# Modulation rows through TensorE in four 32-column tiles, and modulated tokens by wide instructions, in a fused two-block kernel on eight cores

### What is the reference?

```python
shift, scale, gate = ada_params(c, ada_w[i], ada_b[i])          # silu(c) @ ada_w[i] + ada_b[i], three vectors of 1024
shift_c, scale_c, gate_c = ada_params(c_ctx, ada_w[i], ada_b[i])
h  = modulate(x, norm_g[i], shift, scale)                       # rms_norm(x) * norm_g * (1 + scale) + shift, 1024 tokens
hc = modulate(ctx, norm_g[i], shift_c, scale_c)                 # 256 context tokens
kc, vc = split_kv(hc @ w_in[:, K0:G0], k_norm)
q, k, v = split_qkv(h @ w_in, q_norm, k_norm)                   # q and k: norm by heads of 64, then axial rope
o = diff_attention(q, concat(kc, k), concat(vc, v), lam)
y = even_output(...)                                            # layer 0; layer 1 is a short convolution, then a pooling block with an FFN
x = x + gate * y
```

### What does the change do?

The "rest" rows no longer go through ScalarE and GpSimd. A copy of the conditioning vector, each value repeated 32 times, is the stationary operand; the four chunks of one k are moved through TensorE in full fp32, 512 columns at a time, each into its own 32 partitions of PSUM (two banks, accumulated over k). This stands in the middle of key tiles 2 to 9, one k each. ScalarE copies the two banks to SBUF before the stage "fq", 8 transposes turn them (before: 32), and VectorE copies one column of each group of 32 (before: 8 reductions). The two banks held the spread norms of the tokens, which ScalarE now copies to SBUF first. Those two banks are also the ones the queries are computed in, so the queries wait for the copy.

The tokens are modulated in place: VectorE multiplies half a tile (512 columns) by the norms in one instruction, ScalarE applies gain and shift in 8 instructions a tile and rounds by half tiles, VectorE subtracts by half tiles; the tile is handed over in halves, not quarters.

```diff
-QUARTERS = 4
 POOL_ORDER = (0, 1, 3, 2)
 SUMMED_HERE = 4
+QUAD = 32
+REST_PARTS = 4
...
+        cond_wide = sb(ctx, "cond_wide", [P, KT, QUAD])
...
-            hT_full = sb(st, "hT_full", [P, KT, P])
...
-                if i < 4:
-                    sp.wait_ge(sem("ada_scaled"), ADA0 + i + 1)
-                else:
-                    sp.wait_ge(sem("ada_added"), i - 3)
+                sp.wait_ge(sem("ada_added"), i + 1)
...
-            return rms_psum[:, t * P:(t + 1) * P] if t < KT else ps[:, REST_BANK, (t - KT) * P:(t - KT + 1) * P]
+            return acc[:, 1, t * P:(t + 1) * P] if t < KT else ps[:, REST_BANK, (t - KT) * P:(t - KT + 1) * P]
...
+                def rest_rows(k):
+
+                    if k == 0:
+                        pe.wait_ge(sem("rms_copied"), 1)
+                        pe.wait_ge(sem("cond_ready"), 2)
+                    for part in range(REST_PARTS):
+                        landed(pe, FIRST["rest"] + REST_PARTS * k + part)
+                    for half in range(2):
+                        for part in range(REST_PARTS):
+                            last = pe.matmul(ps[part * QUAD:(part + 1) * QUAD, RMS_BANK + half, :], cond_wide[:, k, :],
+                                             slot(FIRST["rest"] + REST_PARTS * k + part)[:, half * BANK:(half + 1) * BANK], start=(k == 0), stop=(k == KT - 1),
+                                             skip_group_check=True)
+                    last.then_inc(sem("ada_added"), REST_PARTS)
+
                 def turn_rest(n):
 
+                    pe.wait_ge(sem("rest_copied"), n + 1)
                     if n == 0:
-                        pe.wait_ge(sem("ada_added"), ADA_REST - 4)
-                    elif n == 1:
+                        pe.wait_ge(sem("hT_scaled"), 2 * KEYT)
+                    else:
                         pe.wait_ge(sem("kT_copied"), KEYT)
-                    else:
-                        pe.wait_ge(sem("rest_summed"), n - 1)
                     for j in range(4):
-                        first = (4 * n + j) * P
-                        last = pe.transpose(ps[:, REST_BANKS[n % 2], j * P:(j + 1) * P], acc[:, first // CHUNK, first % CHUNK:first % CHUNK + P], ident)
+                        last = pe.transpose(ps[:, REST_BANKS[n], j * P:(j + 1) * P], acc[:, 0, (4 * n + j) * P:(4 * n + j + 1) * P], ident)
                     last.then_inc(sem("rest_turned"), 1)
...
-                        if k % 2 == 0:
-                            pe.wait_ge(sem("hT_high"), QUARTERS * t + k // 2 + 1)
+                        if k % (KT // 2) == 0:
+                            pe.wait_ge(sem("hT_high"), 2 * t + k // (KT // 2) + 1)
                         if t == 0:
                             pe.wait_ge(sem("kv_high"), k + 1)
                         if t in (1, 2) and k in (4, 7):
                             turn_ada(2 * t + 2 + k // 7)
+                        if t >= 2 and k == KT // 2:
+                            rest_rows(t - 2)
...
+                        pe.wait_ge(sem("rest_copied"), 2)
...
-                    for n in ((0,), (1,), (2,), (3,), (4,), (5, 6), (7,), ())[k]:
-                        turn_rest(n)
+                    if k in (2, 5):
+                        turn_rest(k // 4)
...
-                def scale_rest(i):
-                    landed(act, FIRST["rest"] + i)
-                    if i == 0:
-
-                        act.wait_ge(sem("ada_turned"), 8)
-                    scale_ada(FIRST["rest"] + i, i // 4, acc[:, i, :] if i < 4 else None)
...
+                act.wait_ge(sem("rms_spread"), 1)
+                act.wait_ge(sem("ada_turned"), 4)
+                act.activation(acc[:, 1, :], rms_psum, ACT.Copy).then_inc(sem("rms_copied"), 1)
...
-                    ks = quarter(part)
-                    act.wait_ge(sem("hT_full"), KT * t + ks.stop)
+                    ks = half_of(part)
                     v = 1 if t >= KT else 0
+                    act.wait_ge(sem("hT_scaled"), 2 * t + part + 1)
+                    columns = token_columns(t)
                     for k in range(ks.start, ks.stop):
-                        last = act.activation(hT_hi[:, t % 2, k, :], hT_full[:, k, :], ACT.Identity, bias=ada[:, v, k:k + 1])
-                    last.then_inc(sem("hT_high"), 1)
+                        last = act.activation(columns[:, k, :], columns[:, k, :], ACT.Identity, scale=gain[:, v, k:k + 1], bias=ada[:, v, k:k + 1])
+                    last.then_inc(sem("hT_shifted"), 1)
+                    act.wait_ge(sem("hT_shifted"), 2 * t + part + 1)
+                    act.activation(hT_hi[:, t % 2, ks, :], columns[:, ks, :], ACT.Copy).then_inc(sem("hT_high"), 1)
...
-                    if t >= 2:
-                        for i in range(5 * (t - 2), min(ADA_REST, 5 * (t - 2) + 2)):
-                            scale_rest(i)
...
+                act.wait_ge(sem("ada_added"), ADA_REST)
+                act.wait_ge(sem("ada_turned"), 8)
+                for half in range(2):
+                    act.activation(acc[:, 0, half * BANK:(half + 1) * BANK], ps[:, RMS_BANK + half, :], ACT.Copy).then_inc(sem("rest_copied"), 1)
...
-                for i in range(4, ADA_REST):
-                    add_product(i % 4, FIRST["rest"] + i, "ada_added", ADA0 + i + 1, max(0, i - 7))
...
+                dve.tensor_copy(cond_wide[:, :, :], cond[:, 0:KT].unsqueeze(2).broadcast_to([P, KT, QUAD])).then_inc(sem("cond_ready"), 1)
...
-                def hT_full_part(t, part):
-
-                    v = 1 if t >= KT else 0
+                def hT_scaled(t, part):
+
+                    ks = half_of(part)
                     if part == 0:
                         dve.wait_ge(sem(f"x_in{t}"), 32)
                         if t == 0:
-                            dve.wait_ge(sem("rms_spread"), 1)
+                            dve.wait_ge(sem("rms_copied"), 1)
                         elif t == KT:
-                            dve.wait_ge(sem("ctx_spread"), 1)
-                    for k in range(quarter(part).start, quarter(part).stop):
-                        dve.scalar_tensor_tensor(out=hT_full[:, k, :], in0=token_columns(t)[:, k, :], scalar=gain[:, v, k:k + 1], in1=token_rstd(t),
-                                                 op0=ALU.mult, op1=ALU.mult).then_inc(sem("hT_full"), 1)
+                            dve.wait_ge(sem("rms_spread"), 2)
+                    columns = token_columns(t)[:, ks, :]
+                    dve.tensor_tensor(columns, columns, token_rstd(t).unsqueeze(1).broadcast_to([P, KT // 2, P]), ALU.mult).then_inc(sem("hT_scaled"), 1)
 
                 def hT_low(t, part):
 
-                    v = 1 if t >= KT else 0
-                    dve.wait_ge(sem("hT_high"), QUARTERS * t + part + 1)
-                    for k in range(quarter(part).start, quarter(part).stop):
-                        last = dve.scalar_tensor_tensor(out=hT_lo[:, t % 2, k, :], in0=hT_full[:, k, :], scalar=ada[:, v, k:k + 1],
-                                                        in1=hT_hi[:, t % 2, k, :].bitcast(F32), op0=ALU.add, op1=ALU.subtract)
-                    last.then_inc(sem("hT_low"), 1)
+                    ks = half_of(part)
+                    dve.wait_ge(sem("hT_high"), 2 * t + part + 1)
+                    dve.tensor_tensor(hT_lo[:, t % 2, ks, :], token_columns(t)[:, ks, :], hT_hi[:, t % 2, ks, :].bitcast(F32), ALU.subtract).then_inc(sem("hT_low"), 1)
 
                 def rest_sum(n):
                     dve.wait_ge(sem("rest_turned"), n + 1)
-                    dve.tensor_reduce(ada_rest[:, 4 * n:4 * n + 4], ps[:, REST_BANKS[n % 2], :].rearrange("p (j n) -> p j n", n=P), AX_X, ALU.add)\
-                       .then_inc(sem("rest_summed"), 1)
+                    columns = ps[:, REST_BANKS[n], :].rearrange("p (j part r) -> p j part r", j=4, r=QUAD)[:, :, :, 0]
+                    dve.tensor_copy(ada_rest[:, :].rearrange("p (part j) -> p j part", j=KT)[:, 4 * n:4 * n + 4, :], columns).then_inc(sem("rest_summed"), 1)
...
                     if t + 1 < KEYT:
-                        for part in range(QUARTERS):
-                            hT_full_part(t + 1, part)
-                            if part == 1 and t in (1, 2):
-                                ada_sums(2 * t + 2, 1)
-                            if part:
-                                hT_low(t + 1, part - 1)
-                        hT_low(t + 1, QUARTERS - 1)
+                        for part in range(2):
+                            hT_scaled(t + 1, part)
+                        if t in (1, 2):
+                            ada_sums(2 * t + 2, 1)
+                        for part in range(2):
+                            hT_low(t + 1, part)
```

More of the change, by code:

```diff
@@ L176, in program @@
             y_ffn = sb(st, "y_ffn", [P, FFN_T, OWN])
-            result = sb(st, "result", [P, D])
+        result = acc[:, 0, :]
         def col(name, j):
@@ L294, in v_of, with half_of @@
             return xs[:, t, BANK + hd * DV:BANK + (hd + 1) * DV]
-        def quarter(part):
```

(64 more changed lines are left out.)

20 lines of the change are left out of this document (10 added, 10 removed).

### What did one profiled run look like?

One profiled execution on the slowest core, in us unless ns is written; L12 is line 12 of the kernel. 1 busy time (PEld: TensorE's weight loads), 2 busy tenths in 40 slices (PEclk: granted clock), 3 DMA queues, 4 the chain that ended last, 5 costly groups with the idle time before them and its releaser, 6 DMA issues.

```text
span 583.5 us, 7804 instructions; the slowest of 8 cores (578.5 to 583.5 us)
## 1 busy us (share of the span) xinstructions
PE 506.2 (87%) x3080; PEld 455.5 (78%) x3080; DVE 398.3 (68%) x615; ACT 229.1 (39%) x400; POOL 165.2 (28%) x95
## 2 busy tenths in 40 slices
PE   5867269999759776999969979999999599999997
PEld 5867257888547665887969858999999599999875
DVE  4899899679998889646885978435111844443986
ACT  5543464377336644510523711220021214332873
POOL 0686951014567556300000450200000410000152
PEclk9988567888677688999999989999999699999999
DMA  8992899353364446236024701799988379999992
GB/s 250 333 322 73 260 300 343 124 146 107 109 213 133 126 142 180 73 120 201 12 72 145 215 2 29 214 256 254 267 269 251 84 201 328 303 302 291 318 320 105
DMA packets 39380, 113.68 MB, mean 195 GB/s; under 512 B 3632, under 2 KB 6960, under 8 KB 39344
## 3 DMA queue, kind: packets, MB, share of 16 engines
q1 hardware_dynamic: 39344, 113.19, 63.4%
HBM read 112.65 MB, written 0.52 MB: 194 GB/s over the span
## 4 chain that ended last, share of the span: by engine, by line
PE 47%; DVE 35%; ACT 6%; issue 5%; DMA 3%; POOL 2%; SPq 1%; POOLq 0%; DVEq 0%; ACTq 0%
PE ps L578 16%; PE ps L698 11%; PE ps L492 7%; DVE acc L1085 5%; DVE k_tmp L1177 4%; DVE acc L1288 4%; PE ps L720 3%; DMA xs<-in_x 2%; PE ps L529 2%; DVE hT_lo L1148 2%; DVE acc L1306 2%; DVE k_tmp L1180 2%; POOL out_lo L1040 2%; DVE hT_full L1140 2%; PE ps L505 1%
## 5 line engine op out<-in xcount | busy, mean ns | idle before, releaser
L978 POOL TENSOR_TENSOR acc<-acc,ring 128x1024 f32<-128x1024 f32 x44 | 117.3, 2696 | 106.8 <-ACT ring L757 106.8
L492 PE MATMUL ps<-kv_hi,hT_hi 128*128 128x512 f32 x160 | 60.1, 462 | 7.0 <-issue 5.1
L698 PE MATMUL ps<-cg,ring 128*128 128x130 f32 x576 | 64.5, 275 | 0.0
L698 PEld LDWEIGHTS ps<-cg,ring 128*128 128x128 f32 x576 | 64.4, 191 | 0.0
L492 PE MATMUL ps<-kv_hi,hT_lo 128*128 128x512 f32 x160 | 57.6, 446 | 1.5 <-DVE hT_lo L1148 1.5
L492 PE MATMUL ps<-kv_lo,hT_hi 128*128 128x512 f32 x160 | 58.1, 449 | 0.9 <-DVE kv_lo L1128 0.9
L757 ACT ACTIVATE ring<-ring,cond 128x1024 f32<-128x1024 f32 x44 | 48.6, 1140 | 21.0 <-DVE acc L1085 20.9
L412 PE MATMUL ps<-dft,xs 128*128 128x148 f32 x256 | 40.8, 329 | 17.0 <-DVE xs L1067 17.0
L412 PEld LDWEIGHTS ps<-dft,xs 128*128 128x128 f32 x256 | 39.6, 224 | 18.0 <-DVE xs L1067 17.9
L800 ACT ACTIVATE hT_hi<-hT_full,ada 128x128 fp32r<-128x128 f32 x80 | 26.8, 392 | 67.0 <-DVE hT_full L1140 66.8
L578 PE MATMUL ps<-pool,ring 128*128 128x148 f32 x384 | 48.5, 289 | 0.0
(11 more groups left out here) (206 smaller groups left out, 861.3 us busy)
## 6 DMA issues: line engine op xcount, KB each, us to landing
ring<-in_ada_w SPq DMA_DIRECT2D x48, 512.0 KB, 5.4
ring<-in_ffn_w_in SPq DMA_DIRECT2D x40, 512.0 KB, 7.0
ring<-in_odd_w_in SPq DMA_DIRECT2D x32, 512.0 KB, 6.0
ring<-in_even_w_in SPq DMA_DIRECT2D x24, 512.0 KB, 4.5
ring<-in_ffn_w_out SPq DMA_DIRECT2D x22, 512.0 KB, 6.8
xs<-in_token_columns SPq DMA_DIRECT2D x10, 512.0 KB, 11.6
xs<-in_x SPq DMA_DIRECT2D x8, 512.0 KB, 11.7
ring<-in_even_w_out SPq DMA_DIRECT2D x8, 512.0 KB, 4.5
```

The source lines that it names most:

```text
L492: last = pe.matmul(ps[:, KV_BANK(t) + half, :], tok[:, t % 2, k, :], w[:, k, half * BANK:(half + 1) * BANK], start=(k == 0 and part == 0), ...
L698: last = pe.matmul(piece(FFN_BANK(g), j, TAIL), block(c, (k % per_chunk) * 2 * n + j), src[:, k, T0:T0 + TAIL], start=(k == 0 and j % PER_ ...
L978: pool.tensor_tensor(acc[:, part, :], acc[:, part, :], slot(c), ALU.add).then_inc(sem(done), 1)
```

### How fast was the old version?

| what | value |
|---|---|
| time, median of 3 | 610.92 us |
| profiled execution, span of its slowest core (core 1) | 583.5 us |
| spans of the other cores | 578.5 to 583.1 us |
| busy: PE, DVE, ACT, POOL | 506.2, 398.3, 229.1, 165.2 us |
| chain that ended last | PE 47%, DVE 35%, ACT 6%, issue 5%, DMA 3%, POOL 2% |
| window 96 to 115 us: PE, DVE, POOL busy; granted clock | 19.00, 13.58, 0.00 us; 0.81 |
| window 190 to 210 us: PE, DVE, POOL busy; granted clock | 15.59, 18.03, 14.09 us; 0.71 |
| window 245 to 290 us: PE, DVE, POOL busy; granted clock | 44.64, 27.65, 0.00 us; 1.00 |

### What was expected?

The prediction took VectorE, stretched by GpSimd's additions, to bound the key stage from tile 2, and TensorE after the change. Its terms, -9 + 3 - 2.7 - 4.5 = -13 us, gave 598 us, range 587 to 618.

### Did it help?

New time over old: 0.969, so faster.

With the change the kernel takes 591.51 us (4 runs, 591.0 to 592.42) against 610.86 us before (4 runs, 609.78 to 611.9): ratio 0.969, 95% interval 0.9672 to 0.9708, 19.4 us less. That lies within the predicted range of 587 to 618 us around 598.

A forecast was written before the change was run, and what follows sets the result against it.

The forecast's parts named there:

- What bounded the key stage: Key stage, tiles 2 to 9: GpSimd's additions stretch VectorE's rope products (2.6 us each); without them TensorE bounds it.
- The column tiles: Key tiles 2 to 9: eight added products per tile run mostly side by side, 2.3 us, 2.8 at clock 0.81.
- The key stage: Tiles 2 to 9: a tile costs 15.9 us instead of 17.0, eight cost 127 instead of 136: 9 us saved.
- the 9 of the sum: The forecast's saving in key tiles 2 to 9: 9 us.
- From the last key tile to the first scores: Behind the last keys: +3 us wait, -2.7 us transposes, -4.5 us before the first scores; 4.2 us less.
- The wait of the queries for ScalarE's copy: Behind the last keys: queries wait until ScalarE has copied the modulation rows, +3 us.
- the 5 us between the last transposes and the first scores: Before the first scores: this stretch shrinks, as rotated queries no longer stand behind reductions, -4.5 us.
- the transposes' 2.7 us: Behind the key stage: six of eight groups of transposes of 0.45 us go, -2.7 us.
- All later stages shift with it: Stages behind the first scores: they shift with the summed saving of 13 us.
- the 13 us of the sum: Whole kernel: -9 + 3 - 2.7 - 4.5 = -13 us, so 598 us.

### Why was the prediction right, and where it was not?

**What bounded the key stage: right, and shown.** I said that VectorE held the stage because GpSimd's additions of the modulation rows stretched its rope products, and that without them TensorE would bound it. With nothing but the 28 additions left out of the kernel before, the product of 128x256 went from 2594 to 419 ns, the key stage ended at 212.9 instead of about 244 us, and the kernel took 0.959 of its time. With 28 such additions put beside the whole change, TensorE's idle time in the stage grew from 2.3 to 12 us on six of the cores (to 10 us on two), the stage ended 10 to 16 us later than with the change alone, and the gain was gone (mean span 607.0 us, with the change 598.7, before 605.1). With the wide token instructions alone the kernel was 1% slower (1.0054 to 1.0156); with the column tiles alone it gained as much as with both (6.6 us of the mean span). This is the main cause of the shorter time: the change takes GpSimd's adding away from beside VectorE, whose rope product falls from 2594 to 418 ns, TensorE does the adding in 15 to 18 us, and the key stage gets 16 to 24 us shorter.

The Trainium skill, page "SBUF — State Buffer", section "Who interferes with whom", says that a VectorE instruction with two inputs in SBUF contends with a GpSimd instruction that reads SBUF. The 2594 against 418 ns for one and the same product agree.

**The column tiles: right in kind, over-priced.** I took three quarters of a perfect overlap, 2.3 us for eight products at full clock and 2.8 at 0.81. They took 1.85 and 2.24 us; with all four rows in one column tile they took 6.98 and 8.52 us, so the overlap is 3.8-fold of 4. That is 0.6 us a tile, 4.5 us in the stage at 0.81. The page "TensorE: Matmul & The Clock Gate" of the Trainium skill, section "Measured speedup vs the span model", gives 2.38 for three column tiles with 512 columns; four full-fp32 ones did better here.

**The key stage: 9 us predicted, 24 us in the first pair of profiles, 15.8 us on one chip.** A tile without a gap takes 15.6 us at a clock of 0.81, where I had 15.9. By that price eight tiles give 11 us, near the 9 of the sum. What lies above it is the clock: I held it at 0.81 throughout, but in the profile after TensorE had 1.00 in most of the stage, and a tile took 13.0 us. On the one chip both were profiled on, the change had 0.81 until 160 us and 1.00 from 190 to 220 us; the kernel before had 0.71 to 0.78 there, with gaps. So what the change gives depends on the clock: the stage of the kernel before, which VectorE holds, took 163 to 169 us on every core at mean clocks from 0.75 to 0.89, and with the change, where TensorE holds it, it took 151 us at 0.86 and 138 at 0.98.

**From the last key tile to the first scores: 4.2 us less predicted, 2.4 us more measured at the same clock of 0.81 (core 0 of the one chip). This step failed.** It had three terms. The wait of the queries for ScalarE's copy was put at 3 us and is 4.3 to 4.4: TensorE sits idle while ScalarE squares and copies the last tile's keys and values, then takes a square root, one more copy and the two of the rows. Behind that wait the query stage took 10.96 us at a mean clock of 0.75, where before it took 9.72 us at 0.81 (both on one chip), which I had not priced. And the 5 us between the last transposes and the first scores, of which I took off 4.5, were never a gap: the chain of waits leaves TensorE there for VectorE, but TensorE was busy for 4.85 of those 5.21 us with the last two steps of the stage, which ends at 274.6 us and not at 270:

```profile
269.75:274.96 5.21, 4.85 (x24) 3.53 (x23) 5.06 (x9) 0.33 (x2) 0.00 (x0) 1.00 0.65 189
```

Only the transposes' 2.7 us were there to be won (3.1 us at 0.81).

**"All later stages shift with it": this step failed too, and it is why so little of a 16 us shorter stage is left.** The instructions of the later stages are the same, but their clock is not. On the chip where both were profiled the projections took 8.8 us more with the change, at 0.85 against 0.91 on core 0; on core 4 of the same two executions they took 24.7 us more, at 0.81 against 0.93, and the spans of cores 4 to 7 were no shorter. In the first pair of profiles they took 179.5 us against 169.4 at 0.89 against 0.95, and the FFN 130.5 against 115.3 at 0.83 against 1.00. Leaving the additions out of the kernel before showed it again: 30 us less in the key stage, projections at 0.81 for 191.1 us on the slowest core, and 25 us less at the end of the mean core. Over all runs of the two later sessions a core's span times its mean clock was 501 and 508 us before and 507 and 515 us with the change: counted at full clock the change makes a core 6 us longer, and it ends sooner only because the mean clock rises from 0.828 to 0.847 and from 0.851 to 0.872. In the key stage the rise goes with the gaps: behind them the clock of the kernel before was at 0.50, the lower of the two levels (168 to 178 us on core 0 of the one chip), and with the change it was at 0.81 or 1.00 throughout from tile 2 on. That a denser key stage *causes* the lower clock of the projections is what most of the profiles suggest. In the three in which GpSimd adds beside the keys and TensorE has over 20 us of gaps there (the kernel before twice, and with the wide token instructions alone), the projections took 166 to 174 us on all 24 cores; in five with a stage nearly without gaps (the change three times, the column tiles alone, and the kernel before without additions) they took over 176 us on 38 of 40 cores. But with all four rows in one column tile, also without gaps, they took 165 to 168 us on six of eight cores, and in one execution of the change cores took from 168 to 192 us. So the cause was not isolated.

**The headline.** 598 us was predicted and 591.5 measured, so the direction was right and the range held, but the 19.4 us are not the 13 us of the sum come true; that the two lie so near is in part luck, as a step that gave more than it was priced at met two that took back. The same two kernels gave 0.990 (0.9817 to 0.9979) in a second session and an unclear 1.0033 (0.9946 to 1.012) in a third, with a mean core 6.4 (± 3.0) and 7.8 us (± 3.8) faster, a little over 1%. Even this is near the noise: in the second session two sets of runs of the unaltered kernel before lay 4.0 us (± 2.2) apart, and against the faster set the gain is 2.4 us (± 3.2). The sum with the measured terms at a clock of 0.81 is 11 us from the key stage, less 1 at its start and 2.4 behind it, 7 to 8 us: that is what the stages add up to at one clock, and the later sessions agree with it within their noise. The other 12 us of the first session most likely go with the clock of its slowest cores. They fit the size of one step of the clock in one stage (the FFN: 114.5 us at 1.00, 131 at 0.82, on cores of one execution), but the spans of the timed runs of the kernel before were not recorded there, so that this is what happened in that session is argued, not shown.

### What carries over to other kernels?

Before taking work off a busy VectorE, look at what GpSimd does beside it: here one product took six times its own time, and adding up weights on TensorE with the vector stationary, four 32-column tiles side by side, cost 1.9 us where GpSimd had needed four additions of 2.5 us and slowed its neighbour. Where the chain of waits leaves an engine, ask what that engine was doing meanwhile before counting the stretch as a gap. On eight cores, compare two kernels stage by stage at the same granted clock and over many runs; a difference of a few per cent from one session and a pair of profiles is within what one step of the granted clock in one stage does.

### What did the runs show of the hardware?

- The granted clock of a busy TensorE was at 0.81 or at 1.00 of 2.4 GHz for tens of microseconds each. 1.00 is the upper of its two levels of 1.2 and 2.4 GHz, and 0.81 lies between them. It does not come from gaps, for TensorE was busy without a break from 500 to 540 us at 0.81 on core 0 and at 1.00 on core 4 of one execution. The page "TensorE: Matmul & The Clock Gate" of the Trainium skill, section "Seeing it yourself", has a peak-current limit that takes a whole die to 13/16 (0.8125) of the clock. The value agrees, the reach does not: here the cores went in pairs within a die. Spans and mean clocks of the change in the third session:

```profile
core 4: 586.7 us, clock 0.878
core 5: 584.3 us, clock 0.875
core 6: 598.1 us, clock 0.862
core 7: 597.3 us, clock 0.870
```

  In the key stage of that execution cores 4 and 5 had 0.86 and 0.85, and cores 6 and 7 had 0.98 and 0.97; in the projections it was 0.96 and 0.97 against 0.79 and 0.81.
- Four column tiles of 32 with full-fp32 products of 512 columns ran 3.8 times as fast as one (1.85 against 6.98 us).
- In the stretch in which GpSimd adds (134 to 225 us of the kernel before), VectorE's product of 128x256 with both inputs in SBUF took 2594 ns in the mean where it takes 418 ns with the change, and a sum of 128x512 2712 for 692 ns; a product of 128x512 with one input in PSUM took 692 ns in both.
- A stop of 4.3 us was followed by a stretch of 11 us at a mean clock of 0.75, on a core that had 1.00 before the stop and 0.81 after that stretch.
